# First projections in the order q, k, v, u, s, and the gate biases, layer norm rows and x of block 1 loaded behind w_in's fourth block

**Profiler page.** The page is one execution under the profiler, slowest core; times in us unless marked ns, Lnnn a source line. Parts: engine busy times, 40 slices in busy tenths (PEclk is TensorE's granted clock), DMA queues, the critical chain, the costliest instruction groups (busy, mean ns, idle before and its releaser), DMA issues.

```text
span 1977.2 us, 28612 instructions; the slowest of 8 cores (1964.1 to 1977.2 us)
## 1 busy us (share of the span) xinstructions
PE 1747.3 (88%) x10464; PEld 865.6 (44%) x10464; DVE 924.3 (47%) x1878; ACT 654.9 (33%) x1029; POOL 222.2 (11%) x208
## 2 busy tenths in 40 slices
PE   0679788987898888988669999999999999999998
PEld 0344344444443444444334444444444444444443
DVE  1226265763547685764562442615334261532515
ACT  0244446566653456656511111111111111111110
POOL 1203111110111111122220000100000010000001
PEclk9989889999999999999979999999999999999999
DMA  9967511111102111019199120302102020110201
GB/s 188 187 120 86 86 65 44 65 44 65 44 30 97 66 65 64 33 58 146 48 199 190 44 85 12 117 1 75 54 26 103 11 96 22 65 64 11 96 1 64
DMA packets 89052, 145.21 MB, mean 73 GB/s; under 512 B 22099, under 2 KB 59219, under 8 KB 88918
## 3 DMA queue, kind: packets, MB, share of 16 engines
q1 hardware_dynamic: 31670, 106.16, 15.7%
q0 software_dynamic: 57248, 37.23, 14.7%
HBM read 147.04 MB, written 33.55 MB: 91 GB/s over the span
## 4 chain that ended last, share of the span: by engine, by line
PE 71%; DVE 11%; issue 6%; ACT 5%; DMA 4%; POOL 2%; another core or an unknown queue 0%; DVEq 0%; ACTq 0%; POOLq 0%; SPq 0%
PE pair L625 15%; PE pair L620 15%; PE bank L637 15%; PE pair L447 5%; PE bank L544 4%; ACT P L754 3%; DMA kT<-ada_w 3%; PE pair L522 3%; PE pair L490 3%; PE bank L447 3%; PE bank L490 2%; PE bank L585 1%; DVE small L901 1%; DVE osb L986 1%; DVE xbuf L896 1%
## 5 line engine op out<-in xcount | busy, mean ns | idle before, releaser
L754 ACT ACTIVATE P<-pair 128x1024 bf16<-128x1024 f32 (+1 forms) x320 | 285.5, 897 | 229.0 <-PE pair L527 137.8
L620 PE MATMUL pair<-h2T,wg_sb 128*128 128x512 bf16 x1408 | 333.3, 380 | 4.3 <-DVE ytmp L888 4.3
L625 PE MATMUL pair<-h2T,wu_sb 128*128 128x512 bf16 x1408 | 333.6, 380 | 0.0
L1082 DVE TENSOR_TENSOR gT<-pair,sg 128x512 bf16<-128x512 f32 x176 | 121.0, 691 | 440.8 <-PE pair L625 440.8
L637 PE MATMUL bank<-wd_sb,gT 128*128 128x512 bf16 x1408 | 308.6, 379 | 0.0
L811 ACT ACTIVATE sg<-pair 128x512 f32<-128x512 f32 x176 | 105.2, 598 | 557.8 <-PE pair L620 557.8
L620 PEld LDWEIGHTS pair<-h2T,wg_sb 128*128 128x128 bf16 x1408 | 137.8, 98 | 170.9 <-issue 5.2
L625 PEld LDWEIGHTS pair<-h2T,wu_sb 128*128 128x128 bf16 x1408 | 138.1, 98 | 167.2 <-issue 1.9
L637 PEld LDWEIGHTS bank<-wd_sb,gT 128*128 128x128 bf16 x1408 | 137.8, 98 | 159.8
L544 PE MATMUL bank<-V,P 128*128 128x129 bf16 x2176 | 183.3, 225 | 9.9 <-ACT P L754 9.1
L447 PE MATMUL pair<-w_in_sb,hT 128*128 128x512 bf16 x672 | 169.5, 390 | 22.7 <-DVE rtmp L938 16.0
(11 more groups left out here) (156 smaller groups left out, 1760.9 us busy)
## 6 DMA issues: line engine op xcount, KB each, us to landing
xbuf<-x SPq DMA_DIRECT2D x64, 512.0 KB, 5.3
y<-xbuf SPq DMA_DIRECT2D x32, 512.0 KB, 2.7
xt<-y SPq DMA_DIRECT2D x32, 512.0 KB, 4.6
xr<-y SPq DMA_DIRECT2D x32, 512.0 KB, 3.6
y<-xr SPq DMA_DIRECT2D x32, 512.0 KB, 2.7
wg_sb<-w_gate POOLq DMA_DIRECT2D x11, 512.0 KB, 17.2
wu_sb<-w_up POOLq DMA_DIRECT2D x11, 512.0 KB, 20.2
wd_sb<-w_down POOLq DMA_DIRECT2D x11, 512.0 KB, 37.3
```

Source lines behind the costliest of these rows:

```text
L620: mm = pe.matmul(banks[bg][:, :], wg[f // 2][:, kc, (f % 2) * 128:(f % 2 + 1) * 128], h2T[:, kc, :], start=(kc == 0), stop=(kc == 7))
L625: mm = pe.matmul(banks[bu][:, :], wu[f // 2][:, kc, (f % 2) * 128:(f % 2 + 1) * 128], h2T[:, kc, :], start=(kc == 0), stop=(kc == 7))
L754: a = act.activation(out=Pt[n % 3][:, :, q0:512], in_=pairs[pair_of(gb, kt)][:, :, q0:512], func=AF.Exp, scale=0.125)
L1082: i = v.tensor_tensor(out=gT[:, f, :], in0=banks[2 * (f % 2) + 1][:, :], in1=sg[f % 2][:], op=ALU.mult)
```

**Starting point.**

| what | value |
|---|---|
| median of the runs | 1976.71 us (lowest 1973.96) |
| the profiled execution | 1978.21 us, span 1977.2 us |
| TensorE busy | 1747.3 us, 88% of the span |
| VectorE, ScalarE, GpSimd busy | 924.3, 654.9, 222.2 us |
| mean granted TensorE clock of the slowest core | 0.969 |
| chain that ended last | PE 71%, DVE 11%, issue 6%, ACT 5%, DMA 4% |
| 85 to 122 us: PE busy, DMA share | 26.30 of 37 us, 1.16 |
| 122 to 205 us: PE busy, DMA share | 73.40 of 83 us, 0.56 |

**Reference program.**

```python
mod = c_act @ ada_w[l] + ada_b[l]
shift1, scale1, gate1, shift2, scale2, gate2 = [m[:, None, :] for m in jnp.split(mod, 6, axis=-1)]
h = x * (1.0 + scale1) + shift1
proj = h @ w_in[l]        # q, k, v: 512 columns each, then u and s of the gating
attn_out = _diff_attention(proj[..., :o1], proj[..., o1:o2], proj[..., o2:o3], ...)
sgu_out = _spatial_gating(jax.nn.gelu(proj[..., o3:], approximate=False), ...)
mix = jnp.concatenate([attn_out, sgu_out], axis=-1) @ w_o[l]
x = _layernorm(ALPHA * x + gate1 * mix, ln1_g[l], ln1_b[l])
h2 = x * (1.0 + scale2) + shift2
ffn = _swiglu(h2, w_gate[l], w_up[l], w_down[l])
x = _layernorm(ALPHA * x + gate2 * ffn, ln2_g[l], ln2_b[l])
```

**Change tried.** In block 0 the list now has the projections of q and k (with the transposes of the rotated tiles between them), then v, then u, then s; before it had u, s, v, and q and k last. The columns of w_in are loaded in that same order. SyncE waits for w_in's fourth column block (block 3) before it loads the gate biases and the layer norm rows, and so x of block 1, which stands behind them in its queue. ScalarE's wait for the last reader of hT in block 0 is now for s instead of k, and the wait for hT before the first projection falls to q, which already has it.

```diff
--- before.py
+++ after.py
@@ -269,18 +269,19 @@
 
     plan = [("mod", jj) for jj in range(N_EARLY)]
     plan += [("x", 0, kc) for kc in range(8)]
+    for tt in range(4):
+        plan += [(kind, 0, tt, p) for kind in "qk" for p in range(2)]
+        if tt > 0:
+            plan += [("qkT", 0, tt - 1, w) for w in range(2)]
+    plan += [("v", 0, 0, 0), ("v", 0, 0, 1)]
+    plan += [("qkT", 0, 3, w) for w in range(2)]
+    plan += [("v", 0, tt, p) for tt in range(1, 4) for p in range(2)]
     plan += [("u", 0, j, p) for j in range(4) for p in range(2)]
     for tt in range(4):
         if tt > 0:
             plan += [("sgB", 0, tt - 1)]
         plan += [("s", 0, tt, 0), ("s", 0, tt, 1)]
     plan += [("sgB", 0, 3)]
-    plan += [("v", 0, tt, p) for tt in range(4) for p in range(2)]
-    for tt in range(4):
-        plan += [(kind, 0, tt, p) for kind in "qk" for p in range(2)]
-        if tt > 0:
-            plan += [("qkT", 0, tt - 1, w) for w in range(2)]
-    plan += [("qkT", 0, 3, w) for w in range(2)]
     for gb in range(NGB):
         if gb > 0:
             plan += between_blocks(gb)
@@ -359,7 +360,7 @@
                 "sv": "catsgu", "wo": "ywo", "ot": "catatt", "mod": "modev"}[g[0]], g
 
     def hT_last(gb):
-        return {0: "k", BATCH2: "v"}.get(gb, "s"), gb, 3
+        return {BATCH2: "v"}.get(gb, "s"), gb, 3
 
     p_no = {}
     for it in plan:
@@ -424,7 +425,6 @@
             if part == 0:
                 bank_for(g)
                 if gb == 0 and j == 0:
-                    pe.wait_ge(sem("hT"), at("hT", ("x", gb, 7)))
                     pe.wait_ge(sem("win3"), 16)
             bank = banks[bank_no[g]]
             for kc in range(part * 4, part * 4 + 4):
@@ -1147,7 +1147,7 @@
         up(pool.memset(V[:, 0:8, :, 128:130], 1.0), "vone", 0)
         load_ada(2)
         load_ada(3)
-        for blk in (3, 4, 2, 0, 1):
+        for blk in (0, 1, 2, 3, 4):
             up(pool.dma_start(out=w_in[:, :, blk * 512:(blk + 1) * 512],
                               in_=win_d[:, blk * 512:(blk + 1) * 512].rearrange("(kc p) n -> p kc n", p=128)), "win%d" % blk, None, 16)
         load_ada(4)
@@ -1280,6 +1280,7 @@
 
         for tt in range(4):
             load_a1(0, tt)
+        sp.wait_ge(sem("win3"), 16)
         for dst, c0 in ((g1bc, 2 * D), (g2bc, 5 * D)):
             for b in range(2):
                 up(sp.dma_start(out=dst[:, b, :], in_=adab_d[0:1, c0:c0 + D].partition_broadcast(128)), "gbias", None, 16)
```

**Predicted.** The prediction took the kernel, where the change acts, as bound by DMA transfers until about 120 us, with TensorE waiting. A 20 us gain less 6 us given back made 14 us: 1963 us, 8 times in 10 between 1955 and 1973.

**Effect.** The edit saved 0.61% of the run time.

The changed kernel took 1966.22 us (median of 6 runs, 1963.34 to 1968.21). Its ratio to the kernel before is 0.9939, with a 95% interval of 0.9929 to 0.9949: about 12 us, or 0.6%, faster. Some runs, here and in the experiments, were slow ones on a part of the cores (two of the six of before, which lift its median to 1980.45 us); every ratio leaves them out. The profiled execution has a span of 1967.2 us on its slowest core, core 5, where before it was core 3 with 1977.2 us.

The account below looks back on a forecast made before the run.

Parts of the forecast that it names:

- The step on the early slice: Start: with 3 MB of biases and rows behind w_in's fourth block, ada_w's fourth early slice lands near 51 us, not 62.7.
- the blocks of w_in would end earlier: Block 0's w_in loads: 6.5 us a block after the slice; k near 64 us, v 71, u 77, s 84.
- Taking x of block 1 out of that window: w_in's load window: the 2 MB of x of block 1 leave it, worth 7.5 us at 3.8 us a MB.
- the sum for the first exponential of attention: Start of attention: 64 us for k, 20 for rotation and transposes, 20 for v, u, s: 104 us, gaining 20 us.
- the give-back: Start of attention: a stall at x of block 1, landing near 112 us, and rotation no longer hidden cost 6 us.
- all later stages shift: After the start of attention: all later stages move by the summed gain of 14 us.
- The strongest way to the other side: x of block 1 lands near 125 us or later, so attention starts early and merely waits: 1979 us, not faster.

**Why the prediction was right in its outcome, and where its steps missed.**

The forecast was 1963 us within 1955 to 1973; the kernel took 1966.22 us. The direction and the size held. The step on the early slice was right; two later ones missed in opposite directions, by 6.5 us and by about 3 us, so the close sum is in part luck.

The main cause: the last early slice of ada_w, on which the transposes of x and all projections wait, no longer shares the DMA engines with 3 MB of gate biases and layer norm rows. The first transpose of x moved from 62.7 us to 51.2 us, median of the eight cores, 11.5 us, where the whole kernel gained about 12 us. With these loads moved alone the kernel took 0.9947 of the time before (0.9924 to 0.9971); with the order changed alone it took 0.9999 (0.9987 to 1.0010). The prediction had priced these loads by the share of the engines that SyncE's queue used per MB, 3.8 us, so 11.3 us for the 3 MB, with 51 us as the slice's landing: right to within a microsecond. The closeness is partly luck. 3.8 us is a mean over all loads of that queue; when the 3.15 MB left the first 68 us, its share fell by 9.8 us, 3.1 us a MB. The slice before the last one came early too, by 7.6 us (43.7 instead of 51.3 us, median). Why the last one gained 11.5 us and not 9.8 us is not shown.

The Trainium skill says on its page "DMA: Bandwidth & Descriptors", in "Queues, rings and completion order", that each DMA engine goes round the queues that have work for it, a packet at a time. The traces agree that the engines are shared: with 3 MB in SyncE's queue the slice in GpSimd's queue came 11.5 us later. In what portions the engines went round is not seen in them.

That the blocks of w_in would end earlier also held: k's was forecast for 64 us and came at 63.3 us, the last for 84 us and came at 87.4 us (medians of the cores). Taking x of block 1 out of that window had been put at 7.5 us. With x of block 1 loaded early, and all else as changed, the last block landed 6.1 us later, the first exponential came 3.3 us later, and the kernel took 1.2 us more, which is within the intervals.

The step that failed first was the sum for the first exponential of attention: k's columns at 64 us, 20 us from there to the exponential, and 20 us of projections of v, u and s, "64 + 20 + 20 gives 104, a gain of 20 us". The first exponential comes at 107.66 us in the median and the gain there is 13.5 us. First, the sum took the slowest core's 123.95 us as its start, while the median core stood at 121.15 us. Second, it rounded down: from k's matmuls to the exponential the trace of before has 21.4 us (102.53 to 123.95 us), and twelve groups of 1.73 us are 20.8 us. Against that, k's first group took 3.33 us there and takes 1.89 us now, at the higher clock. Third, and most, it counted v, u and s as time of TensorE only. The four s tiles stand last in the new order, and each gelu of ScalarE waits for VectorE's layer norm of the tile two before; then comes the load of the exponential's table, and TensorE idled 4.57 us. With s ahead of u, the stretch from the first transpose to the first exponential fell from 56.5 to 53.4 us and the kernel took 0.9912 of the time before (0.9885 to 0.9940). The Trainium skill's page "ScalarE: Activation LUTs", in "What ACT_TABLE_LOAD costs", gives 1283 ns for such a load and about as much again for a drain. The load took 1.28 us here; no drain shows, for the gelu ahead of it ended at 103.98 us, the load started at 104.00 us and the exponential at 105.29 us, and the measurement decides.

The same tail eats what the new order brings at the start. With the order alone changed, the waits for w_in's blocks fell from 5.7 to 3.5 us on the median core, but about 3 us of waiting for ScalarE came in front of attention (4.6 us on the slowest core, 1.4 us before), and the first exponential came only 1.25 us earlier. That the order would be worth something without the tail is likely but not shown, for s ahead of u was run only together with the moved loads.

The second step that failed was the give-back: a stall of TensorE at x of block 1, with a little hidden rotation, put at 6 us. x of block 1 landed at 108.3 us in the median and at 110.5 us on the slowest core, close to the forecast 112, but attention reached it only at 110.3 us: one core of eight waited, 1.8 us. With x of block 1 loaded early no core waited, and the kernel was not faster (0.9942, 0.9919 to 0.9964). What was given back went elsewhere: of the 13.5 us gained at the first exponential 10.1 us are left when x of block 3 is transposed.

Most of that went at the last two slices of ada_w before x of block 3, and not in the waits for them: TensorE waits for the two 9.95 us before and 9.55 us after in the median. It went in the matmuls behind these waits. The timelines of TensorE on the slowest cores, core 3 before and core 5 after:

```profile
224.28 3.57 PE L403 MATMUL pair<-V,cact 128*128 128x512 bf16 x8 [11.17 <-DMA V<-ada_w]
227.64 2.24 PE L403 MATMUL bank<-V,cact 128*128 128x512 bf16 x8
...
232.04 3.62 PE L403 MATMUL pair<-kT,cact 128*128 128x512 bf16 x16
```

```profile
201.85 3.57 PE L404 MATMUL pair<-V,cact 128*128 128x512 bf16 x8 [4.42 <-DMA V<-ada_w]
205.22 3.20 PE L404 MATMUL bank<-V,cact 128*128 128x512 bf16 x8
...
215.73 6.46 PE L404 MATMUL pair<-kT,cact 128*128 128x512 bf16 x16 [4.99 <-DMA kT<-ada_w]
```

Before, this core waited once, for both slices; the granted clock was 0.50 (1.2 GHz) from 224 to 228 us and 1.00 (2.4 GHz) from 232 us. After, it waited twice, and the matmuls behind both waits ran at a mean granted clock of 0.54 and 0.55. Over the eight cores these 32 matmuls take 9.4 us before and 11.7 us after in the median, 2.3 us of the 3.4 us. In the changed kernel seven cores wait twice, 2.9 us or longer each time, and need 11.3 to 13.0 us; before, one core did (10.4 us), and the others needed 8.5 to 9.9 us. The same happened with the order alone changed (10.7 us), whose lead of 1.25 us was gone by then. What the other 1 us was is open. The clock had given as much in the start: from the first transpose to the first exponential TensorE is busy 46.8 us before and 44.4 us after for the same matmuls, at a mean granted clock of 0.94 and 0.98.

That all later stages shift held from there on: from x of block 3 to the end the cores need 1643.7 us after and 1644.6 us before (differences of the medians).

The strongest way to the other side, x of block 1 landing near 125 us, did not happen on any core; the latest was 111.1 us.

**What to carry to other kernels.**

When a kernel starts with the DMA engines full, a load that nobody needs for the next 100 us can still hold back the one that everybody waits for, even if it stands in another engine's queue (here 3 MB cost 11.5 us): look for such loads ahead of the first dependent one and put them behind it. A price per MB read from the profile, 3.1 to 3.8 us here, gives the size. In this kernel changing the order of the work was worth nothing while the same landing held it all (0.9999). And when an order is changed, look at what stands last: a chain over ScalarE and VectorE that was hidden in the middle shows in full in front of the next stage.

**What the runs showed that was not expected.**

The same row of layer norm parameters (512 KB) took 31.7 us to land near the start and 15.7 us behind the fourth block, although the engines are busy at both times; in the first place 2 MB of x more stood ahead of it in its own queue, which may be the reason and was not tried.

The place of four gelus in ScalarE's list was worth 3.1 us of the start of attention (56.5 against 53.4 us from the first transpose), with no change in its work.

Two waits of TensorE cost more here than one with nearly the same sum: with 9.55 instead of 9.95 us of waiting for two slices of ada_w, the 32 matmuls behind them took 2.3 us more, for more of them ran at the lower clock.
